# Two reorderings in a hybrid decoder trunk: exponentials ahead of output split and bank copy, token sums ahead of three products

**Profile.** How to read it: one execution, slowest core, us unless ns; L and a number is a source line. 1 busy time by engine, 2 the same in 40 slices (tenths; PEclk the granted TensorE clock), 3 DMA queues, 4 the chain that set the end, 5 groups by cost and what they waited for, 6 DMA issues and landing times.

```text
span 1745.9 us, 21647 instructions
## 1 busy us (share of the span) xinstructions
PE 1731.0 (99%) x8052; PEld 1414.4 (81%) x8052; DVE 821.6 (47%) x1014; ACT 576.2 (33%) x796; POOL 120.0 (7%) x115
## 2 busy tenths in 40 slices
PE   8999999999999999999999999999999999999999
PEld 6888888887876688888888888888888888888887
DVE  5544443337788554444433254444332654444323
ACT  5333333233336443333322233333222533333211
POOL 0500000112014220000001000000011000000000
PEclk9999999999999999999999999999999999999999
DMA  6333343353420033333333233333332233333331
GB/s 183 102 96 96 96 120 90 91 123 76 99 64 26 14 100 97 97 97 96 111 107 99 85 92 98 97 97 102 107 97 70 85 97 96 96 96 114 99 99 48
DMA packets 321904, 163.93 MB, mean 94 GB/s; under 512 B 15140, under 2 KB 320264, under 8 KB 321864
## 3 DMA queue, kind: packets, MB, share of 16 engines
q1 hardware_dynamic: 321288, 162.92, 32.6%
q10 hardware_dynamic: 576, 0.48, 0.1%
HBM read 160.89 MB, written 2.10 MB: 93 GB/s over the span
## 4 chain that ended last, share of the span: by engine, by line
PE 97%; ACT 1%; DVE 1%; DMA 0%; SPq 0%; issue 0%; POOL 0%; DVEq 0%; ACTq 0%
PE ps_s L546 21%; PE ps_s L548 21%; PE ps_s L547 21%; PE ps_y L546 9%; PE ps_y L548 9%; PE ps_y L547 9%; PE ps_s L855 1%; PE ps_aux L904 1%; PE ps_y L884 1%; ACT scratch L1314 0%; DMA x_in<-in_x 0%; PE ps_stat L741 0%; PE ps_s L852 0%; DVE w_lo L1433 0%; PE ps_s L778 0%; PE ps_s L1031 0%
## 5 line engine op out<-in xcount | busy, mean ns | idle before, releaser
L1433 DVE TENSOR_TENSOR w_lo<-raw,w_hi 128x1024 fp32r<-128x1024 f32 (+2 forms) x272 | 357.5, 1315 | 717.9 <-ACT w_hi L1071 717.7
L546 PE MATMUL ps_s<-xg_hi,w_hi 128*128 128x512 f32 x1568 | 613.9, 392 | 0.2 <-DVE w_lo L1433 0.2
L547 PE MATMUL ps_s<-xg_lo,w_hi 128*128 128x512 f32 x1568 | 610.3, 389 | 0.0
L548 PE MATMUL ps_s<-xg_hi,w_lo 128*128 128x512 f32 x1568 | 610.3, 389 | 0.0
L1071 ACT CAST w_hi<-raw 128x1024 fp32r<-128x1024 f32 (+2 forms) x274 | 306.9, 1121 | 568.7 <-PE ps_y L548 290.5
L546 PEld LDWEIGHTS ps_s<-xg_hi,w_hi 128*128 128x128 f32 x1568 | 294.3, 188 | 64.1 <-issue 1.7
L547 PEld LDWEIGHTS ps_s<-xg_lo,w_hi 128*128 128x128 f32 x1568 | 294.4, 188 | 62.1 <-issue 1.4
L548 PEld LDWEIGHTS ps_s<-xg_hi,w_lo 128*128 128x128 f32 x1568 | 294.3, 188 | 61.8
L546 PE MATMUL ps_y<-act_hi,w_hi 128*128 128x512 f32 x695 | 270.6, 389 | 0.0
L548 PE MATMUL ps_y<-act_hi,w_lo 128*128 128x512 f32 x695 | 270.4, 389 | 0.0
L547 PE MATMUL ps_y<-act_lo,w_hi 128*128 128x512 f32 x695 | 270.4, 389 | 0.0
(11 more groups left out here) (321 smaller groups left out, 940.0 us busy)
## 6 DMA issues: line engine op xcount, KB each, us to landing
raw<-in_ffn_w_gate SPq DMA_DIRECT2D x88, 512.0 KB, 3.8
raw<-in_ffn_w_up SPq DMA_DIRECT2D x88, 512.0 KB, 3.8
raw<-in_ffn_w_down SPq DMA_DIRECT2D x64, 704.0 KB, 4.5
raw<-in_hyb_w_in SPq DMA_DIRECT2D x18, 512.0 KB, 3.8
x_in<-in_x SPq DMA_DIRECT2D x8, 256.0 KB, 5.9
w_raw<-in_hyb_cmp_w SPq DMA_DIRECT2D x4, 512.0 KB, 6.3
raw<-in_hyb_w_in SPq DMA_DIRECT2D x8, 256.0 KB, 3.8
raw<-in_hyb_w_out SPq DMA_DIRECT2D x16, 128.0 KB, 2.9
```

Source lines behind the costliest of these rows:

```text
L546: mm(bank, hi, x_hi, start=first, stop=False, **kw)
L547: mm(bank, hi, x_lo, start=False, stop=False, **kw)
L548: return mm(bank, lo, x_hi, start=False, stop=last, **kw)
L1433: tt(w_lo[:, n % 2, 0:size], raw[:, n % 4, 0:size], f32(w_hi[:, n % 2, 0:size]), ALU.subtract).then_inc(lo_ready, 1)
```

**Timings so far.**

- median of three runs: 1747.85 us (1747.69 to 1748.22)
- profiled execution: 1747.94 us, span 1745.9 us, granted clock 0.999
- TensorE matmul busy: 1731.0 us, 99% of the span
- VectorE busy: 821.6 us, 47%
- ScalarE busy: 576.2 us, 33%
- GpSimd busy: 120.0 us, 7%
- chain of work that ended last: TensorE 97%, ScalarE 1%, VectorE 1%
- ScalarE's exponentials of the attention (line 1314): first at 510.7 us, last at 589.9 us
- the pooling's band products (line 1031): first at 1370.9 us

**Task.**

```python
def nsa_core(...):                                   # per chunk of 128 queries
    p_cmp = masked_softmax(einsum(q_c, kc) * scale)  # 31 compressed blocks
    o_cmp = einsum(p_cmp, vc)
    ...
    o_slc = einsum(masked_softmax(einsum(q_c, kg) * scale, mask_s), vg)
    ...
    o_win = einsum(masked_softmax(einsum(q_c, kwc) * scale, mask_w), vwc)
    return g_c[..., 0:1] * o_cmp + g_c[..., 1:2] * o_slc + g_c[..., 2:3] * o_win

def pool_mixer(h, w, scale):                         # windows 2, 4, 8, 16
    for gi, win in enumerate(POOL_WINDOWS):
        ...
        outs.append((mean - hf[..., sl]) @ w[gi])
    return concatenate(outs) * scale
```

**Patch.** In the steps s = 2 and s = 6 of each round ScalarE does the exponentials of step s + 1 (the widest query block, 512 keys) first, then the split of the output (s = 2, not in the first round) and the copy of the turned bank. In all other steps the order is as before. In the tail, `token_sums` stands ahead of the three `mix(3, b, 0)` instead of behind them.

```diff
             pe.wait_ge(lo_ready, U_GROUP[3] + 1)
             pe.wait_ge(xg_lo_ready, KD * XG_OF[4] + 7)
+            token_sums()
             for b in range(NQ - 1):
                 mix(3, b, 0)
-            token_sums()
             pe.wait_ge(ms_ready, STATS.index("x4") + 1)
...
             def attend(j, first=False, last=False):
                 for s in range(8):
+                    if s % 4 == 2:
+                        exps(j, s + 1)
                     if s in (0, 2) and not first:
                         split_output(j - 1, s // 2)
                     if not (first and s == 0):
                         take_probs(j, s - 1)
-                    if not (last and s == 7) and not (first and s == 0):
+                    if s % 4 != 2 and not (last and s == 7) and not (first and s == 0):
                         exps(j, s + 1)
```

**After the run.** The edit hardly moved the run time (+0.33%).

The changed kernel takes 1753.47 us, the median of 7 runs (1750.91 to 1756.01), against 1747.82 us before in 7 runs beside them (1745.62 to 1748.22): +5.65 us, ratio 1.0033, interval 1.0024 to 1.0042. It is slower, and the time lies outside the stated range. Two of the seven runs of the changed kernel have a mean granted clock of 1.000 and took 1750.91 and 1752.26 us, 3.1 and 4.4 us over the median before; the other five have 0.997 to 0.999 and took 1752.07 to 1756.01.

A forecast was written before the change was run, and what follows sets the result against it. TensorE, working in program order, was taken to be held up by banks or probability tiles owed by ScalarE or VectorE. Terms: +2.4 - 0.5 - 0.5 = +1.4 us, 1749.2 us; range 1747.0 to 1751.4.

The forecast's parts named there:

- the path (cast, VectorE's low part, VectorE's own copy, last three transposes): Attention, third step of three heads: the cast waits for the exponentials, so scores start 0.8 us later each, +2.4 in all.
- the term "-0.1 in five places": Attention, seventh steps and first head's third, without a cast: scores start at 569.7 instead of 569.80, -0.5 us in all.
- The -0.5 us for moving the token sums ahead of three products: Tail: TensorE idles about 0.3 us for the squares' sum, then puts nine products into the root's wait; -0.5 us.
- The way to slower that the forecast named: Attention: displaced copies delay transposes by full exponentials, 1.38 us at three places, 0.4 at five: +6 us, 1754; slower 0.09.

**Why the prediction was wrong.**

The main cause of the 5.65 us: ScalarE does its list in order, so the exponentials that go first, in the third and the seventh step (s = 2 and s = 6) of each of the four rounds, hold back its copy of a bank of transposed probabilities, by their own 1.34 us and by the time that they first wait for VectorE's maximum. TensorE, which needs that bank for its next transposes, waits 7.7 us for it in eight places, where it had waited 0.3 us. Against it stand a wait of the scores for the exponentials that shrank from 1.9 to 0.3 us, and one of 0.7 us for a scaled tile that is gone. Measured from load to load of the scores in the profiled execution, the net of these delays was 4.5 us of the attention's 6.0; with the wait in the first round filled by other products, the attention was longer by just those 4.5 us and the kernel by 3.87. The other 1.5 us are TensorE's clock, which fell to half behind the longest wait. That the copies are the cause is shown place by place; that the idle wait brings the clock down is supported, not settled.

Point by point:

- The mechanism, copies displaced by the exponentials, was named, and for the third step of the three later rounds, where ScalarE also casts the output, the path (cast, VectorE's low part, VectorE's own copy, last three transposes) and the size were right: +0.8 us each forecast, +0.74 and 0.09 behind it measured. With these three places alone the kernel took 1.8 us more, and its trace 2.5 us.
- The step that failed is the term "-0.1 in five places": at the places without a cast the scores were to start a tenth earlier. It was read from the seventh step of one round and carried over to the first round's third step and to all seventh steps. Only two of the five places are like that one, and even there the tenth was lost again (0.00 in all). In the first round's third step the scores did not wait for the exponentials at all, and the copy had begun 0.9 us before the maximum was there; moved behind the exponentials it came 2.3 us later and cost 0.93 us and 0.08 behind. In the first round's seventh step ScalarE has a cast of 1.05 us just ahead, which makes the copy late: +0.45 us. In the last round's seventh step no further scores can start earlier: +0.43 us. The five places together, forecast at -0.5 us, took 2.0 us: 1.01 with the first place alone, 0.97 with the seventh steps alone.
- The clock was not in the forecast. In the first round's third step the new wait is 1.96 us long, and in the profiled execution the granted clock was 0.50 for some 3 us after it: four products of 256 columns took 1.23 us instead of 0.70, and the stretch to the next scores 1.6 us more. With only this place changed, the runs spread from 1747.6 to 1751.8 us and three of eleven had a mean clock of 0.998; with 14 products put into the wait, on another chip, they lay between 1747.2 and 1748.9 and none did.
- The -0.5 us for moving the token sums ahead of three products in the pooling layer's tail was mis-sized: it is 0.0. The wait for the root that the products were to fill was only 0.44 us, less than the whole gain forecast, and the wait for the sum of the squares that the earlier token sums ran into, forecast at 0.3, is 0.42. With this hunk alone the kernel took 1747.64 us against 1747.41.
- The way to slower that the forecast named, and held unlikely, had nearly the right total, +6 us, by other parts, so that agreement is luck: it had 1.38 us at each of three places and 0.4 at five, and measured were 0.83 at three, 1.0 and 1.5 of clock at one, and 0.5, 0.0, 0.0 and 0.4 at the others.

In the changed kernel's trace ScalarE stands idle for 0.87 us ahead of the first round's exponentials while the bank that it could copy is ready, since the copy is behind them in its list. The Trainium skill says on the page "TensorE: Matmul & The Clock Gate" (Architectural detail: the array is 16× 32×32, not 1× 128×128) that ScalarE's and VectorE's queues are strictly first in, first out. The trace agrees, with these 0.87 us.

TensorE's granted clock went from 1.00 to 0.50 behind the wait of 1.96 us and back. The same page of the Trainium skill (Part 1: The HAM clock gate) says that the clock of TensorE depends on how busy it has lately been and has two levels, 1.2 and 2.4 GHz. The rows agree, 0.50 and 1.00 of full speed, with 1.96 us of waiting ahead of the fall.

**What to carry to other kernels.**

Where an engine works through one list, an operation moved to the front delays all that it passes by its own wait as well as its length; look up for every place, not for one, whether the operation's input is there and who waits for what it passes. A place read from one round of a loop stands only for rounds with the same neighbours: the first and the last round, with other casts ahead and no scores behind, paid most here. And a wait of some two microseconds on TensorE can cost more than itself: in one of the two traces with such a wait in the attention the products behind it ran at half the clock.

**What the hardware showed that was not expected.**

The fall of TensorE's clock after a wait of 1.96 us, and that it does not come each time: with the same wait of 1.96 us at the same place it fell to 0.50 in one profiled execution and stayed at 1.00 in another. The kernel with that wait has the wider spread of times: 1750.9 to 1756.0 us in 7 runs of the changed kernel, 1745.6 to 1748.2 in as many of the one before. After the waits of 1.03 us and less in the attention the clock stayed at 1.00 in these traces; the three slowest of the eleven runs with only the third steps of the later rounds changed had a mean of 0.999, so falls there in other executions are not excluded.

VectorE's scaling of 512 columns took 1.88 and 1.55 us in the two places where GpSimd was at work on a split of weights at the same time, and 0.55 us in the other six; before, it was 1.42 and 0.90 in those two. Its mean went from 700 to 838 ns with the change. It had no visible part in the result: both come right behind the seventh step of the first two rounds, and what is lost there, 0.08 and 0.09 us, is lost as well behind that of the third round, 0.09, where the scaling took 0.55.
